# Pool products and the first gate chunk placed inside the attention loop; swapped keys copied by DMA

**Trace summary.** The page is one execution under the profiler, slowest core; times in us unless marked ns, Lnnn a source line. Parts: engine busy times, 40 slices in busy tenths (PEclk is TensorE's granted clock), DMA queues, the critical chain, the costliest instruction groups (busy, mean ns, idle before and its releaser), DMA issues.

```text
span 1661.1 us, 27024 instructions
## 1 busy us (share of the span) xinstructions
PE 1495.5 (90%) x9566; PEld 1290.0 (78%) x9567; DVE 949.1 (57%) x1853; ACT 564.4 (34%) x910; POOL 462.2 (28%) x303
## 2 busy tenths in 40 slices
PE   4999578999999789858999999999999999999960
PEld 3787356888887667648999988888888999999950
DVE  6322783212223966586556677777777655665647
ACT  4322773111212202201333444444444334334332
POOL 0031000000000774311434444444454322222224
PEclk9999789999999989879999999999999999999985
DMA  5111000111113122256899999999999999999965
GB/s 159 38 51 51 1 1 26 43 47 51 51 51 142 74 77 92 76 225 224 253 283 276 310 317 318 316 317 312 322 305 326 330 381 372 372 378 370 372 166 201
DMA packets 111421, 335.37 MB, mean 202 GB/s; under 512 B 11649, under 2 KB 51103, under 8 KB 94967
## 3 DMA queue, kind: packets, MB, share of 16 engines
q1 hardware_dynamic: 88471, 257.31, 40.7%
q0 software_dynamic: 22880, 77.12, 19.5%
HBM read 283.27 MB, written 51.12 MB: 201 GB/s over the span
## 4 chain that ended last, share of the span: by engine, by line
PE 79%; DVE 10%; DMA 6%; ACT 3%; issue 2%; SPq 0%; ACTq 0%; DVEq 0%; POOLq 0%
PE bank L938 28%; PE bank L722 25%; PE bank L978 9%; DMA W<-in_w_exp_up_dram 5%; PE bank L838 5%; PE bank L974 4%; PE bank L926 3%; PE bank L921 1%; DVE S_sb L1335 1%; DVE small L1338 1%; PE bank L766 1%; DVE XT L1389 1%; PE bank L880 1%; DVE accin L1723 1%; PE bank L930 1%
## 5 line engine op out<-in xcount | busy, mean ns | idle before, releaser
L938 PE MATMUL bank<-xgT,W 128*128 128x148 f32 (+2 forms) x4096 | 515.7, 287 | 4.2 <-DMA W<-in_w_exp_up_dram 2.7
L938 PEld LDWEIGHTS bank<-xgT,W 128*128 128x128 f32 x4096 | 503.5, 191 | 5.0 <-issue 4.9
L722 PE MATMUL bank<-XT,u_hi 128*128 128x512 f32 x992 | 306.2, 390 | 3.4 <-DVE XT L1415 1.8
L656 POOL DMA_INDIRECT acc_rows<-ysb,sidx x100 | 175.2, 1752 | 365.8 <-DVE ysb L1651 206.0
L722 PEld LDWEIGHTS bank<-XT,u_hi 128*128 128x128 f32 x992 | 185.7, 188 | 43.5 <-issue 3.4
L1698 DVE TENSOR_TENSOR wd_lo<-W,wd_hi 128x2048 fp32r<-128x2048 f32 x64 | 146.7, 2292 | 112.7 <-ACT wd_hi L1213 112.7
L1273 DVE TENSOR_TENSOR u_lo<-u_raw,u_hi 128x1024 fp32r<-128x1024 f32 x45 | 62.0, 1383 | 236.1 <-ACT u_hi L1042 236.1
L722 PE MATMUL bank<-XT,u_lo 128*128 128x512 f32 x496 | 193.0, 389 | 0.0
L1202 ACT ACTIVATE sig<-bank 128x296 f32<-128x296 f32 (+2 forms) x64 | 26.0, 407 | 378.3 <-PE bank L938 378.3
L633 POOL DMA_INDIRECT xg<-x_rows,gidx x77 | 93.4, 1213 | 210.2 <-DVE gidx L1532 202.3
L585 POOL TENSOR_TENSOR xh<-xh,g1b 128x1024 f32<-128x1024 f32 x8 | 22.6, 2821 | 417.5 <-DVE xh L1398 417.5
(11 more groups left out here) (291 smaller groups left out, 2231.6 us busy)
## 6 DMA issues: line engine op xcount, KB each, us to landing
W<-in_w_exp_gate_dram SPq DMA_DIRECT2D x64, 1024.0 KB, 9.0
W<-in_w_exp_up_dram SPq DMA_DIRECT2D x64, 1024.0 KB, 11.5
W<-in_w_exp_down_dram SPq DMA_DIRECT2D x64, 1024.0 KB, 9.5
u_raw<-in_w_in_dram SPq DMA_DIRECT2D x26, 512.0 KB, 4.0
xin<-in_x_dram SPq DMA_DIRECT2D x8, 512.0 KB, 3.7
xh<-in_x_dram SPq DMA_DIRECT2D x8, 512.0 KB, 12.5
x_rows<-xh SPq DMA_DIRECT2D x8, 512.0 KB
acc_rows<-xh SPq DMA_DIRECT2D x8, 512.0 KB, 2.8
```

What stands on the lines that cost most here:

```text
L656: gp.indirect_dma_start(out=acc_dram[:, :], out_offset=bass.IndirectOffsetOnAxis(ap=sidx[j][0:size, c:c + 1], axis=0), in_=ysb[j % 2][0:si ...
L722: last = mm(out, (hi, lo)[a][:, cols_of(k)], rhs_of(k, b), start=i + q == 0, stop=i == len(chunks) - 1 and q == 2)
L938: last = mm(bank[3 + q][:, f * SLOTS:f * SLOTS + slots], W[j][:, q * 2048 + c * FF + f * P:q * 2048 + c * FF + (f + 1) * P], xgT[j][:, c, ...
```

**Old kernel.**

| | us |
|---|---|
| median of 3 runs (lowest to highest) | 1662.13 (1661.25 to 1664.43) |
| the profiled execution, its own time | 1662.89 |
| its span | 1661.1 |
| mean granted TensorE clock, of full speed | 0.958 |

**Task.**

```python
def _mixer(x, w_in, b_in, w_pool, pool_scale, sinks, w_br_pool, w_br_attn, w_out):
    h = jnp.einsum('bsd,de->bse', x, w_in) + b_in
    u, q, k, v, g_pool, g_attn = jnp.split(h, list(SPLIT_POINTS), axis=-1)
    y_pool = jnp.einsum('bsp,pd->bsd', _pool_mixer(u, w_pool, pool_scale), w_br_pool)
    o = _sliding_window_attention(q, k, v, sinks)        # 8 query heads, 2 key heads, window 128
    y_attn = jnp.einsum('bse,ed->bsd', o, w_br_attn)
    merged = jax.nn.sigmoid(g_pool) * y_pool + jax.nn.sigmoid(g_attn) * y_attn
    return jnp.einsum('bsd,de->bse', merged, w_out)
```

**Modification.** The order of the units becomes keys, four queries, values, four of u. The first six (`NHEAD`) are multiplied ahead of attention. The products of the four u units (groups 0 to 7) and of the first chunk's two gate units (groups 8 to 11) are issued by a new function `fill(count)`, a few at a time, between the steps of attention: one group after the scores of block 0 and one after those of block 1; then a quarter of a group behind each of the four quads of transposes of a block, and half a group in block 6; the last group behind the loop. VectorE evicts the u groups (`take_u`) instead of ScalarE, behind the statistics of a block. Groups 0 and 2 to 7 use bank 7, group 1 bank 6, and the weighted values only bank 6 where they had banks 6 and 7 in turn. Each group from 2 to 7 waits for the eviction of the one before it.

The swapped keys are no projected unit any more: SP copies the two halves of the keys crosswise from SBUF to SBUF. POOL takes the low parts of six units (8 to 13) beside its ladders. The mixing comes behind the loop, with ScalarE scaling straight into the high part and VectorE computing the low part from the bank. The order of the first chunk's branch products changes with it. The mixing weights are loaded behind the transposes of block 6, and some buffers move.

```diff
-        win_k = [("u", g, g * P) for g in range(POOL_G)] + [("q", c, 512 + c * P) for c in range(QC)] + \
-                [("k", 0, K_COL), ("k", 1, None), ("v", 0, V_COL)]
+        win_k = [("k", 0, K_COL)] + [("q", c, 512 + c * P) for c in range(QC)] + [("v", 0, V_COL)] + \
+                [("u", g, g * P) for g in range(POOL_G)]
         NPROJ = len(win_k)
+        NHEAD = NPROJ - POOL_G
+        GROUP = ND * 3
...
# SP
             for n in range(2, U_OUT + 4):
                 load_unit(n)
+                if n == 4:
+                    sp.wait_ge(proj_taken, 2)
+                    sp.dma_start(kT[0:HD, 1, :], kT[HD:P, 0, :]).then_inc(k_swapped, 16)
+                    sp.dma_start(kT[HD:P, 1, :], kT[0:HD, 0, :]).then_inc(k_swapped, 16)
+                if n == U_MERGE + 3:
+                    sp.wait_ge(pt_ready, 4 * (NT - 1))
+                    sp.dma_start(wpool[:, :, :], w_pool[0].rearrange("g c d -> c g d")).then_inc(wpool_loaded, 16)
...
# POOL
+            def unit_low(k):
+                raw, hi, lo = unit(k)
+                pool.wait_ge(unit_hi, k + 1)
+                pool.wait_ge(unit_split, k)
+                gp.tensor_tensor(lo[:, :], raw[:, :], hi[:, :].bitcast(f32), ALU.subtract).then_inc(unit_split, 1)
+
+            unit_low(NHEAD + 2)
             for g in range(POOL_G):
-                pool.wait_ge(proj_taken, 2 * (g + 1))
+                unit_low(NHEAD + 3 + g)
+                pool.wait_ge(u_taken, 2 * (g + 1))
                 if g >= 1:
                     pool.wait_ge(pdiff_ready, g)
...
+            unit_low(NHEAD + 3 + POOL_G)
...
# TensorE
-            for n in range(NPROJ):
+            for n in range(NHEAD):
                 pe.wait_ge(unit_split, n + 1)
...
+            def fill(count):
+                for i in range(done[0], done[0] + count):
+                    g, r = divmod(i, GROUP)
+                    n, h = NHEAD + g // 2, g % 2
+                    k, q = divmod(r, 3)
+                    out = bank[g - 2 * POOL_G] if g >= 2 * POOL_G else bank[6 if g == 1 else 7]
+                    if r == 0:
+                        pe.wait_ge(unit_split, n + 1)
+                        if g == 2:
+                            pe.wait_ge(u_taken, 1)
+                        elif 2 < g < 2 * POOL_G:
+                            pe.wait_ge(u_taken, g)
+                        elif g >= 2 * POOL_G:
+                            pe.wait_ge(sc_taken, HEADS * NT)
+                    _, hi, lo = unit(n)
+                    last = mm(out[:, :], (hi, lo)[SPLIT[q][0]][:, chunk_cols(k)], XT[:, h, SPLIT[q][1], k, :],
+                              start=r == 0, stop=r == GROUP - 1)
+                    if r == GROUP - 1:
+                        last.then_inc(proj_ready if g < 2 * POOL_G else mg_ready, 1)
+                done[0] += count
+
+            def mix(m):
+                g, h = divmod(m, 2)
                 pe.wait_ge(pdiff_ready, g + 1)
+                if m >= 2:
+                    pe.wait_ge(mixed_taken, m - 1)
+                mm(bank[4 + m % 2][:, :], wpool[:, g, :], pdiff[:, g, h * HALF:(h + 1) * HALF],
+                   start=True, stop=True).then_inc(mixed_ready, 1)
...
+            pe.wait_ge(k_swapped, 32)
             scores_of(0)
+            fill(GROUP)
             scores_of(1)
+            fill(GROUP)
             pe.wait_ge(v_taken, 2)
-            pe.wait_ge(m_full_ready, 2 * POOL_G)
             for b in range(NT):
                 kbs = (0, 1) if b else (1,)
+                piece = GROUP // 2 if b == NT - 2 else GROUP // 4
...
                     last.then_inc(pt_ready, 1)
+                    fill(piece)
                 if b + 2 < NT:
                     scores_of(b + 2)
 
                 pe.wait_ge(pt_taken, 4 * b + 4)
-                if b >= 2:
-                    pe.wait_ge(o_taken, b - 1)
+                if b:
+                    pe.wait_ge(o_taken, b)
+                else:
+                    pe.wait_ge(u_taken, 2)
...
+            pe.wait_ge(pt_taken, 4 * NT)
+            pe.wait_ge(wpool_loaded, 16)
+            for m in range(0, POOL_G, 2):
+                fill(GROUP // 2)
+                mix(m)
+                mix(m + 1)
...
+            pe.wait_ge(o_taken, NT)
+            pe.wait_ge(unit_split, U_MERGE + 3)
+            for h in range(2):
+                branch(0, 1, h, oT)
+                mix(POOL_G + 2 * h)
+                mix(POOL_G + 2 * h + 1)
+            pe.wait_ge(mixed_taken, 2 * POOL_G)
+            for h in range(2):
+                branch(0, 0, h, mixT)
+            for c in range(1, ND):
...
# ScalarE
+            unit_high(NHEAD + 2)
+            unit_high(NHEAD + 3)
...
+                if b % 2:
+                    unit_high(NHEAD + 4 + b // 2)
+
+            def mixed_high(m):
+                g, h = divmod(m, 2)
+                act.wait_ge(mixed_ready, m + 1)
+                A(mixT[:, 0, g, h * HALF:(h + 1) * HALF], bank[4 + m % 2][:, :], ACT.Copy,
+                  scale=cols[:, C_PS + g:C_PS + g + 1]).then_inc(m_hi_ready, 1)
...
# VectorE
+            def take_u(f):
+                g, h = divmod(f, 2)
+                dve.wait_ge(proj_ready, 2 * NHEAD + f + 1)
+                v.tensor_scalar(uT[:, g, h * HALF:(h + 1) * HALF], bank[6 if f == 1 else 7][:, :], cols[:, g:g + 1], None,
+                                ALU.add).then_inc(u_taken, 1)
...
             softmax_statistics(0)
+            take_u(0)
             denominators(0)
             softmax_statistics(1)
+            take_u(1)
...
                     softmax_statistics(b + 2)
+                    take_u(b + 2)
+                if b in (3, 5, 6):
+                    pool_difference((3, 5, 6).index(b))
                 dve.wait_ge(o_hi_ready, b + 1)
...
+            for m in range(2 * POOL_G):
+                if m == POOL_G:
+                    pool_difference(POOL_G - 1)
+                mixed_low(m)
+            dve.wait_ge(unit_split, U_MERGE + 4)
```

More of the change, by code:

```diff
@@ L386, in pieces @@
             if n < U_MERGE:
-                return 2 if win_k[n][2] is None else 1
+                return 1
             if n < U_OUT:
@@ L801, in _, with branch @@
                 last.then_inc(pv_ready, 1)
-            for c in range(ND):
+            pe.wait_ge(pt_taken, 4 * NT)
[4 more added lines that the diff above has]
+                mix(m + 1)
+            def branch(c, i, h, src):
+                product(bank[4 + 2 * i + h][:, :], U_MERGE + 3 * c + 2, lambda k: slice((4 * i + k) * P, (4 * i + k + 1) * P),
+                        lambda k, b: src[:, b, k, h * HALF:(h + 1) * HALF], range(4)).then_inc(mg_ready, 1)
+            pe.wait_ge(o_taken, NT)
[8 more added lines that the diff above has]
+            for c in range(1, ND):
                 for q in range(3):
@@ L819, in _ @@
                             for h in range(2):
-                                if c:
-                                    pe.wait_ge(merged_ready, 2 * (c - 1) + h + 1)
-                                product(bank[4 + 2 * i + h][:, :], n, lambda k: slice((4 * i + k) * P, (4 * i + k + 1) * P),
-                                        lambda k, b: src[:, b, k, h * HALF:(h + 1) * HALF], range(4)).then_inc(mg_ready, 1)
+                                pe.wait_ge(merged_ready, 2 * (c - 1) + h + 1)
+                                branch(c, i, h, src)
             pe.wait_ge(sg_ready, 4 * ND)
@@ L1060, in _ @@
                     unit_high(n // ND)
-            for n in range(NPROJ):
-                if n + 2 < NPROJ + 2:
-                    unit_high(n + 2)
+            for n in range(NHEAD):
+                unit_high(n + 2)
                 kind, c, col = win_k[n]
-                dst = {"u": uT, "q": qT, "k": kT}[kind][:, c, :] if kind != "v" else vT[:, :]
-                bcol = C_KSW if col is None else col // P
+                dst = {"q": qT, "k": kT}[kind][:, c, :] if kind != "v" else vT[:, :]
+                bcol = col // P
                 for h in range(2):
@@ L1118, in _ @@
                               bias=cols[:, GP_COL // P + q * ND + c:GP_COL // P + q * ND + c + 1]).then_inc(sg_ready, 1)
+                            if c == 0 and q == 1:
+                                for m in range(POOL_G * h, POOL_G * (h + 1)):
+                                    mixed_high(m)
             def piece_high(half, k):
```

72 lines of the change are left out of this document (22 added, 50 removed).

**Predicted.** VectorE's order of work was taken to bound the attention loop. A saving of 44.1 us, less 6 for the clock and 2.5 for POOL, gave 35.6, from a median of 1662.1 to 1626 us; range 1612 to 1640.

**After the run.** Change in run time: -1.7%.

| | before | after |
|---|---|---|
| median of 4 runs each (lowest to highest), us | 1662.11 (1661.25 to 1664.43) | 1633.68 (1631.04 to 1639.80) |
| profiled execution: its own time, span, us | 1662.89, 1661.1 | 1639.8, 1638.0 |
| mean granted TensorE clock | 0.958 | 0.963 |

The ratio is 0.983, with a 95% interval of 0.980 to 0.986: 28.4 us less, where 36 were forecast.

A forecast was written before the change was run, and what follows sets the result against it.

The forecast's parts named there:

- the second rival: Attention loop: POOL's long operations hold up VectorE's short ones, losing 17 to 35 us; 1632 to 1655 us, chance 0.27.
- The head: Before attention: six units, twelve groups of products, end at 105.4 us; scores of block 2 start at 127.7.
- The period: Attention loop, blocks 2 to 6: one block takes 14.3 us through VectorE and TensorE, before clock and POOL costs.
- The pause: Attention loop: TensorE waits about 3 us per block for `take_u`, which stands behind the statistics; five such pauses.
- The clock: Attention loop: TensorE runs at 1.2 GHz for a stretch after pauses; costs 6 us, between 0 and 8.
- POOL beside VectorE: Attention loop: POOL's long operations delay VectorE's short two-input operations; costs 2.5 us, between nothing and 5.
- The rest of the loop and the tail: Blocks 6 and 7 end the loop at 227.8 us; last products, mixing and branch end the first chunk at 252.9.
- The sum up to the first chunk: End of the first of eight chunks: 252.9 us instead of 297.0, saving 44.1 before the clock and POOL costs.
- All that follows is the same work: Everything after the first chunk is unchanged, so the 44.1 us saving, less the two costs, reaches the end.
- Hidden fills: Attention loop: the wait for `take_u` costs nothing and the clock stays high; saves 59 us, 1603, chance 0.12.
- Clock low throughout: From 107 to 228 us TensorE stays at 1.2 GHz; 1709 us, chance 0.03 with anything else on that side.
- The swapped keys: Head: 48 products, 10.9 us of TensorE, go; the two DMA copies that replace them are hidden.

The follow-up runs named there:

- run 5: The kernel before, with each load of an expert's weights in the experts' loop bringing half of its rows; 1661.36 us median.
- Experiment 2: The kernel after, with `take_u` moved ahead of the statistics from block 2 on; 1630.45 us median, ratio 0.975 to the kernel before.
- experiment 3: The kernel after, with twelve thrown-away products ahead of the products of `fill` in each of blocks 1 to 5; 1641.09 us median, ratio 0.982.
- the combination: The kernel after with `take_u` first, weighted values' low part, unit 10's low part and first pool difference moved; 1609.50 us full loads, 1604.88 halved.
- experiment 4: The kernel before, with only the swapped keys copied by DMA and not projected; 1659.88 us median, ratio 0.994.
- run 7: The kernel after with `take_u` ahead of the statistics and halved loads in the experts' loop; 1612.80 us median.
- experiment 8: The kernel after with halved loads in the experts' loop, each of POOL's six low parts computed twice; 1629.12 us median.

**Why the prediction came out as it did.**

The forecast was 1626, its own band 1618 to 1631, its range 1612 to 1640. The measured 1633.7 is in the range, outside the band by 2.7 us, and in the band of the second rival (1632 to 1655), whose mechanism isn't what happened. So the number alone would have pointed to the wrong mechanism. The range is also said to leave out under 2 in 10; by its own shares it is 0.06 + 0.135 + 0.03 = 0.225. Point by point:

- **The head** (twelve groups by 105.4): 106.4. The products took the 55.4 us forecast, but began at 51.03 and not at 50.00, ahead of anything that the diff touches; over all profiles they begin between 50.0 and 51.2 us, and at 50.68 in the kernel before in run 5. So this 1.0 us is the execution's and no step's. The scores of block 2 start at 129.1 and not 127.7, so the steps between were 0.4 us short.
- **The period** (14.3): 14.73 in the block that kept its clock. By the chain, VectorE starts 1.2 after the scores (1.05 said), the statistics take 5.6 (5.6), `take_u` with the hand-over to TensorE 0.9 (0.7), products and transposes 7.1 (7.0). The hand-overs between the engines were left out, a part of the 0.4 x 5 = 2 us.
- **The pause** (about 3 us, on `take_u`): 3.2, once 4.1 and once 4.6, five times, where it was said. Experiment 2 shows that the order of `take_u` and the statistics makes it: with the two changed round no wait on `take_u` was left, and 17 us went, the clock's share among them. Four of the periods lay between 14 and 16.5 us as said; the fifth, 17.67, did not, by POOL's 1.5.
- **The clock** (6, bounds 0 and 8): 6.2, by experiment 3. Four of the five pauses cost 1.4 to 1.6. That the forecast lies so near is partly luck: it took all pauses at a middle value, and one of them cost nothing. The argument that the old loop regained 2.4 GHz within 4 us of work holds for the pauses in the earlier trace rows; behind the one of 4.44 us the low clock lasted from 197.7 to about 203 us. No term hangs on it.
- **POOL beside VectorE** (2.5, bounds 0 and 5): 1.5, in one place (151.72, 1.62 where 0.18 is usual). Doubling POOL's low parts added 2.0 us to the pauses of TensorE and 4.3 to the loop with the clock, not 13 or more, which ends the second rival.
- **The rest of the loop and the tail** (28.6 and 25.1 us): 28.3 and 25.2. The last wait took 1.55 where 1.8 was said.
- **The sum up to the first chunk:** forecast 252.9 + 6 + 2.5 = 261.4, measured 264.0. The 2.6 us are 1.4 up to block 2's scores (1.0 of them the later first product), 1.4 in the loop (five periods of 81.4 us in all, where 71.5 + 8.5 = 80.0 were said), and -0.2 behind it.
- **"All that follows is the same work":** this step failed. The work was the same and its time was not. Up to the output projection it held (33.0 us at the end of the first chunk, 33.0 there); from there to the experts 1.0 us was lost, in a stretch that took 230.4 and 230.9 us in two profiles of the kernel before and 231.3 and 231.1 in two of the kernel after. The experts' stage then gave back 8.9 us in the profiled run, in its last 24 experts, where the DMA engines are full. That share of 1.03 stood in the windows view of the kernel before, and the prediction never looked there, as no edit touched it. With halved loads the change is worth 33.1 us by the medians, 2.5 less than forecast; with full ones it measured 28.4 here and 32 and 41 in the two other comparisons.
- **The rivals.** Hidden fills: the loop waits 18.3 us, so no; in the combination, another kernel, they come true nearly in full: its experts start 57 us earlier than before, where the rival had 59. Clock low throughout: no, 0.92 in the loop.
- **The swapped keys** (10.9 us, copy hidden): 10.9 by the head's products in experiment 4; in the kernel after the copies landed in 5 us, some 50 us ahead of need.
- **POOL's ladders**: nothing waited for them, though those of groups 2 and 3 came later than said, with the loop (219.7 us for the start of the one, 239.5 for the end of the other).

The marks account for the profiled executions: 35.6 us forecast, 23.1 measured by the spans, and of the 12.5 missing 2.6 came up to the first chunk (1.6 from terms a little too small, 1.0 from the later start), 1.0 between the output projection and the experts, and 8.9 in the experts' stage. That the last is a loss of the transfers is shown by halving them; its cause in any one execution stays open. By the medians 7.2 us are missing, and no marks say how these divide.

**What to carry to other kernels.**

When a filler product's bank must be emptied by a second engine, put the emptying ahead of that engine's long work for the next block: one swapped pair of lines was worth 17 us here, half as much as the whole change. A pause of TensorE has a price beyond its length if the clock falls after it (1.4 to 1.6 us each here), and in experiment 3 filling it with thrown-away products gave that back. When a saving in one stage doesn't reach the end, compare fixed marks along the span; if it dies in a stage that didn't change, take load from what is full there, and measure the change again.

**What the runs showed of the hardware that was not expected.**

- One kernel's transfer-bound end took 901.5, 910.9 and 919.6 us in three profiled executions, with identical work and marks within the experts' stage that agree to 0.2 us up to the 38th expert. With half of the bytes it took 898.1 to 898.4 in four kernels, and 901.2 in a fifth, for the clock of its first experts.
- The same pause gave two clocks. TensorE's timeline around the pause before 176 us, in experiment 2 and then in run 7, which has the same instructions:

```profile
176.04 0.63 PE L823 MATMUL bank<-ident,S_sb 128*128 128x128 f32 x4 [2.06 <-DVE PT L1422]
176.42 0.70 PE L778 MATMUL bank<-XT,u_hi 128*128 128x512 f32 x2
...
179.01 1.20 PE L778 MATMUL bank<-XT,u_hi 128*128 128x512 f32 x2
```
```profile
176.23 0.63 PE L823 MATMUL bank<-ident,S_sb 128*128 128x128 f32 x4 [2.06 <-DVE PT L1422]
176.62 0.70 PE L778 MATMUL bank<-XT,u_hi 128*128 128x512 f32 x2
...
178.44 0.71 PE L778 MATMUL bank<-XT,u_hi 128*128 128x512 f32 x2
```

  After 2.06 us of pause in both, two products took 1.20 us in the one and 0.71 in the other. So the length of the pause alone doesn't decide it. The pauses of 3.19 us say the same: of the three in the kernel after the last was not followed by the low clock, and of the three in experiment 8 the first was not. What else decides, no run here isolates.
- A short VectorE operation with a single input in SBUF (L1401, 8 columns) was held up by POOL like one with two: 2.20 us in place of 0.17, until POOL's operation ended.
